# A TensorE sum over channels, taken in part by VectorE, in the normalisation of the conv branch

**Trace summary.** How to read it: one execution, slowest core, us unless ns; L and a number is a source line. 1 busy time by engine, 2 the same in 40 slices (tenths; PEclk the granted TensorE clock), 3 DMA queues, 4 the chain that set the end, 5 groups by cost and what they waited for, 6 DMA issues and landing times.

```text
span 2333.9 us, 32484 instructions
## 1 busy us (share of the span) xinstructions
PE 2270.8 (97%) x10958; PEld 1859.8 (80%) x10958; DVE 1524.9 (65%) x2913; ACT 1268.1 (54%) x2513; POOL 213.6 (9%) x357
## 2 busy tenths in 40 slices
PE   6999999999999999999999999999999989999997
PEld 5778778787888888887888887788788878888885
DVE  4766666666689999968556555465366564456665
ACT  4555555555567676666445555455345445555542
POOL 0001010100023343410000000000000000000000
PEclk9999999999999999999999999999999999999998
DMA  6643343344457767645665656465555545554452
GB/s 196 183 116 109 108 126 108 108 113 120 110 145 195 204 190 203 195 165 205 219 206 198 236 196 212 174 203 189 166 188 173 200 135 193 183 178 145 148 213 90
DMA packets 400615, 393.41 MB, mean 169 GB/s; under 512 B 15296, under 2 KB 284624, under 8 KB 398976
## 3 DMA queue, kind: packets, MB, share of 16 engines
q1 hardware_dynamic: 395968, 369.57, 50.7%
q0 software_dynamic: 4256, 20.38, 2.6%
q10 hardware_dynamic: 288, 2.10, 0.2%
HBM read 387.78 MB, written 4.21 MB: 168 GB/s over the span
## 4 chain that ended last, share of the span: by engine, by line
PE 91%; DVE 5%; ACT 2%; issue 1%; SPq 1%; DMA 1%; POOL 0%; DVEq 0%; ACTq 0%; POOLq 0%
PE pair L424 25%; PE pair L422 25%; PE pair L423 25%; PE RA L624 2%; PE RB L636 2%; PE RB L634 2%; DVE w_lo L402 1%; PE QA L1211 1%; PE RA L1227 1%; PE QA L480 1%; PE RB L628 1%; PE QB L1296 0%; PE QA L870 0%; SPq L370 0%; PE RA L1450 0%
## 5 line engine op out<-in xcount | busy, mean ns | idle before, releaser
L402 DVE TENSOR_TENSOR w_lo<-raw,w_hi 128x512 fp32r<-128x512 f32 x1376 | 927.6, 688 | 441.8 <-ACT w_hi L396 441.4
L396 ACT ACTIVATE w_hi<-raw 128x512 fp32r<-128x512 f32 x1376 | 841.9, 629 | 477.8 <-PE pair L424 468.3
L422 PE MATMUL pair<-w_hi,in_hi 128*128 128x512 f32 x2368 | 977.5, 413 | 11.8 <-DVE w_lo L402 7.4
L424 PE MATMUL pair<-w_hi,in_lo 128*128 128x512 f32 x2368 | 928.0, 392 | 0.0
L423 PE MATMUL pair<-w_lo,in_hi 128*128 128x512 f32 x2368 | 924.6, 390 | 0.0
L422 PEld LDWEIGHTS pair<-w_hi,in_hi 128*128 128x128 f32 x2368 | 446.8, 189 | 98.9 <-DVE w_lo L402 9.6
L424 PEld LDWEIGHTS pair<-w_hi,in_lo 128*128 128x128 f32 x2368 | 445.4, 188 | 95.9
L423 PEld LDWEIGHTS pair<-w_lo,in_hi 128*128 128x128 f32 x2368 | 447.4, 189 | 83.3 <-issue 4.8
L850 DVE SCALAR_TENSOR_TENSOR QB<-upad,cwl,QB 128x256 f32<-128x256 f32 x336 | 147.6, 482 | 0.0
L668 ACT ACTIVATE tri<-RB 128x512 f32<-128x512 f32 x96 | 54.2, 565 | 145.3 <-PE RB L636 145.3
L816 POOL TENSOR_TENSOR acc_p<-acc_p,tap 128x256 f32<-128x256 f32 x96 | 110.6, 1152 | 27.3 <-ACT tap L795 20.6
(11 more groups left out here) (372 smaller groups left out, 2090.4 us busy)
## 6 DMA issues: line engine op xcount, KB each, us to landing
raw<-in_w_in_dram SPq DMA_DIRECT2D x512, 256.0 KB, 3.5
raw<-in_w_in_dram SPq DMA_DIRECT2D x80, 1024.0 KB, 5.1
raw<-in_w_out_dram SPq DMA_DIRECT2D x48, 1024.0 KB, 4.9
raw<-in_w_kv_shared_dram SPq DMA_DIRECT2D x24, 1024.0 KB, 4.9
raw<-in_w_br_a_dram SPq DMA_DIRECT2D x16, 1024.0 KB, 4.9
raw<-in_w_br_b_dram SPq DMA_DIRECT2D x16, 1024.0 KB, 4.9
raw<-in_w_mem_kv_dram SPq DMA_DIRECT2D x16, 1024.0 KB, 4.9
raw<-in_w_ple_gate_dram SPq DMA_DIRECT2D x16, 1024.0 KB, 4.9
```

The source lines that it names most:

```text
L396: act.activation(w_hi[:, u % 2, q % UK], raw[:, u, q % UK], ACT.Copy).then_inc(hi_ready[u], 1)
L402: dve.tensor_tensor(w_lo[:, u % 2, q % UK], raw[:, u, q % UK], w_hi[:, u % 2, q % UK].bitcast(F32), ALU.subtract)\
L422: pe.matmul(o, xh, wh, start=(q == 0), stop=False)
L424: mm = pe.matmul(o, xl, wh, start=False, stop=(q == KC - 1))
```

**Timings so far.**

| | before |
|---|---|
| time, median of 3 runs | 2335.93 us |
| time of the profiled execution | 2335.7 us |
| its span in the trace | 2333.9 us |
| mean granted TensorE clock | 0.994 |
| busy: TensorE, VectorE, ScalarE, GpSimd | 97%, 65%, 54%, 9% |
| chain that ended last: TensorE, VectorE, ScalarE | 91%, 5%, 2% |

**Reference program.**

```python
def layernorm(x, g, b):
    mu = jnp.mean(xf, axis=-1, keepdims=True)
    var = jnp.mean(jnp.square(xf - mu), axis=-1, keepdims=True)
    y = (xf - mu) * lax.rsqrt(var + EPS)
    return y * g + b
...
    proj = h @ w_in[i]
...
    u = jax.nn.glu(glu_in, axis=-1)
    u = causal_depthwise_conv(u, w_dw[i]) + b_dw[i]
    u = jax.nn.silu(layernorm(u, ln_g[i], ln_b[i])) * jax.nn.silu(z_b)
    y_b = u @ w_br_b[i]
    gate_a, gate_b = jnp.split(jax.nn.sigmoid(gate_logits + b_gate[i]), N_BRANCHES, axis=-1)
    mixed = (gate_a * y_a + gate_b * y_b) @ w_out[i]
```

**Modification.** For the mean, VectorE sums each group of four channel chunks elementwise (a `tensor_reduce` that reads 128 x 1024 elements and writes 128 x 256), and TensorE makes one product with ones of each partial sum in place of four of the chunks. For the variance it does the same with ScalarE's squares. The partial sums of the mean lie in `sqb`, those of the variance in a new buffer of two slots, `parts`. The stages are put on other half steps: the mean's first product from half step 2 to 4, the centring from 7 to 13, the variance's products from 10 to 18, the square root from 18 to 25, and the scaling and all that follows it 6 half steps later. The same shift of 6 applies to the lines cut below.

```diff
--- before.py
+++ after.py
@@ -283,6 +283,7 @@
     sqb = sb("sqb", [P, 2, 4, S])
     mub = sb("mub", [P, S])
     rsb = sb("rsb", [P, S])
+    parts = sb("parts", [P, 2, S])
     spot[0] = at_s
     gat = sb("gat", [P, 2, TT, NB])
     mix = sb("mix", [P, TT, NB])
@@ -338,7 +339,7 @@
              "pool_taps", "u_summed", "u_ready", )
     s = {n: sem(n) for n in names}
     tap_done, x_done, x_ready, d_done, t_ready = (sem(n) for n in ("tap_done", "x_done", "x_ready", "d_done", "t_ready"))
-    for n in ("gb_tanh", "mean_ready", "centred", "squared", "var_done", 
+    for n in ("gb_tanh", "parts_summed", "mean_ready", "centred", "squared", "var_done", 
               "rstd_ready", "ln_scaled", "ln_affine", "ln_tanh", "ln_silu", "ln_gated", "ub_hi_done", "ub_lo_done",
               "gat_loaded0", "gat_loaded1", "mix_ready", "mem_loaded0", "mem_loaded1", "vec_loaded", "heads_done",
               "heads_taken", "mo_summed", "mo_scaled", "ms_ready", "ms_rms", "x_added",
@@ -1089,76 +1090,85 @@
 
     def norm_b_pe(pe, at):
         at -= LN0
-        if 2 <= at < 6:
-            c = at - 2
-            for j in range(4 * c, 4 * c + 4):
-                mm = pe.matmul(QA[:, 0:S], ones, ub[:, j], start=(j == 0), stop=(j == KC - 1))
+        if 4 <= at < 12 and at % 2 == 0:
+            c = (at - 4) // 2
+            pe.wait_ge(s["parts_summed"], c + 1)
+            mm = pe.matmul(QA[:, 0:S], ones, sqb[:, 0, c], start=(c == 0), stop=(c == 3))
             if c == 3:
                 mm.then_inc(s["var_done"], 1)
-        if 10 <= at < 18 and at % 2 == 0:
-            c = (at - 10) // 2
-            pe.wait_ge(s["squared"], c + 1)
-            for n in range(4):
-                mm = pe.matmul(QB[:, 0:S], ones, sqb[:, c % 2, n], start=(c + n == 0), stop=(c == 3 and n == 3))
-            mm.then_inc(s["var_done"], 1)
+        if 18 <= at < 26 and at % 2 == 0:
+            c = (at - 18) // 2
+            pe.wait_ge(s["parts_summed"], 4 + c + 1)
+            pe.matmul(QB[:, 0:S], ones, parts[:, c % 2], start=(c == 0), stop=(c == 3)).then_inc(s["var_done"], 1)
 
     def norm_b_act(act, at):
         at -= LN0
-        if at == 6:
+        if at == 11:
             act.wait_ge(s["var_done"], 1)
             act.activation(mub[:, :], QA[:, 0:S], ACT.Copy, scale=1.0 / D).then_inc(s["mean_ready"], 1)
-        if 8 <= at < 16 and at % 2 == 0:
-            c = (at - 8) // 2
+        if 14 <= at < 22 and at % 2 == 0:
+            c = (at - 14) // 2
             act.wait_ge(s["centred"], c + 1)
-            reach(act, s["var_done"], c if c >= 2 else 0)
+            reach(act, s["parts_summed"], 4 + c - 1 if c >= 2 else 0)
             act.activation(sqb[:, c % 2], ub[:, 4 * c:4 * c + 4], ACT.Square).then_inc(s["squared"], 1)
-        if at == 18:
+        if at == 25:
             act.wait_ge(s["var_done"], 5)
             act.activation(rsb[:, :], QB[:, 0:S], ACT.Sqrt, scale=1.0 / D, bias=eps_col[:, :]).then_inc(s["mean_ready"], 1)
...
     def norm_b_dve(dve, at):
         at -= LN0
-        if 7 <= at < 15 and at % 2 == 1:
-            c = (at - 7) // 2
+        if 1 <= at < 9 and at % 2 == 1:
+            c = at // 2
+            dve.wait_ge(s["u_ready"], KC)
+            dve.tensor_reduce(sqb[:, 0, c], ub[:, 4 * c:4 * c + 4].rearrange("p k n -> p n k"), AX.X, ALU.add)\
+               .then_inc(s["parts_summed"], 1)
+        if 16 <= at < 24 and at % 2 == 0:
+            c = (at - 16) // 2
+            dve.wait_ge(s["squared"], c + 1)
+            reach(dve, s["var_done"], c if c >= 2 else 0)
+            dve.tensor_reduce(parts[:, c % 2], sqb[:, c % 2].rearrange("p k n -> p n k"), AX.X, ALU.add)\
+               .then_inc(s["parts_summed"], 1)
+        if 13 <= at < 21 and at % 2 == 1:
+            c = (at - 13) // 2
             dve.wait_ge(s["mean_ready"], 1)
             dve.tensor_tensor(ub[:, 4 * c:4 * c + 4], ub[:, 4 * c:4 * c + 4], row(mub[:, :]), ALU.subtract)\
                .then_inc(s["centred"], 1)
-        if at == 18:
+        if at == 25:
             dve.wait_ge(s["mean_ready"], 2)
             dve.reciprocal(rsb[:, :], rsb[:, :]).then_inc(s["rstd_ready"], 1)
-        if at >= 20 and (at - 20) % 8 == 0 and at < 20 + 32:
-            c = (at - 20) // 8
+        if at >= 26 and (at - 26) % 8 == 0 and at < 26 + 32:
+            c = (at - 26) // 8
...
```

More of the change, by code:

```diff
@@ L1091, in norm_b_pe @@
         at -= LN0
-        if 2 <= at < 6:
-            c = at - 2
-            for j in range(4 * c, 4 * c + 4):
-                mm = pe.matmul(QA[:, 0:S], ones, ub[:, j], start=(j == 0), stop=(j == KC - 1))
+        if 4 <= at < 12 and at % 2 == 0:
+            c = (at - 4) // 2
+            pe.wait_ge(s["parts_summed"], c + 1)
+            mm = pe.matmul(QA[:, 0:S], ones, sqb[:, 0, c], start=(c == 0), stop=(c == 3))
             if c == 3:
                 mm.then_inc(s["var_done"], 1)
-        if 10 <= at < 18 and at % 2 == 0:
-            c = (at - 10) // 2
-            pe.wait_ge(s["squared"], c + 1)
-            for n in range(4):
-                mm = pe.matmul(QB[:, 0:S], ones, sqb[:, c % 2, n], start=(c + n == 0), stop=(c == 3 and n == 3))
-            mm.then_inc(s["var_done"], 1)
+        if 18 <= at < 26 and at % 2 == 0:
+            c = (at - 18) // 2
+            pe.wait_ge(s["parts_summed"], 4 + c + 1)
+            pe.matmul(QB[:, 0:S], ones, parts[:, c % 2], start=(c == 0), stop=(c == 3)).then_inc(s["var_done"], 1)
     def norm_b_act(act, at):
         at -= LN0
-        if at == 6:
+        if at == 11:
             act.wait_ge(s["var_done"], 1)
             act.activation(mub[:, :], QA[:, 0:S], ACT.Copy, scale=1.0 / D).then_inc(s["mean_ready"], 1)
-        if 8 <= at < 16 and at % 2 == 0:
-            c = (at - 8) // 2
+        if 14 <= at < 22 and at % 2 == 0:
+            c = (at - 14) // 2
             act.wait_ge(s["centred"], c + 1)
-            reach(act, s["var_done"], c if c >= 2 else 0)
+            reach(act, s["parts_summed"], 4 + c - 1 if c >= 2 else 0)
             act.activation(sqb[:, c % 2], ub[:, 4 * c:4 * c + 4], ACT.Square).then_inc(s["squared"], 1)
-        if at == 18:
+        if at == 25:
             act.wait_ge(s["var_done"], 5)
             act.activation(rsb[:, :], QB[:, 0:S], ACT.Sqrt, scale=1.0 / D, bias=eps_col[:, :]).then_inc(s["mean_ready"], 1)
-        if at >= 22 and (at - 22) % 8 == 0 and at < 22 + 32:
-            c = (at - 22) // 8
+        if at >= 28 and (at - 28) % 8 == 0 and at < 28 + 32:
+            c = (at - 28) // 8
             act.wait_ge(s["ln_scaled"], c + 1)
@@ L1124, in norm_b_act @@
             ins.then_inc(s["ln_affine"], 1)
-        if at >= 24 and (at - 24) % 8 == 0 and at < 24 + 32:
-            c = (at - 24) // 8
+        if at >= 30 and (at - 30) % 8 == 0 and at < 30 + 32:
+            c = (at - 30) // 8
             act.wait_ge(s["ln_affine"], c + 1)
@@ L1129, in norm_b_act @@
             act.activation(sqb[:, c % 2], ub[:, 4 * c:4 * c + 4], ACT.Tanh, scale=0.5).then_inc(s["ln_tanh"], 1)
-        if at >= 30 and (at - 30) % 8 == 0 and at < 30 + 32:
-            c = (at - 30) // 8
+        if at >= 36 and (at - 36) % 8 == 0 and at < 36 + 32:
+            c = (at - 36) // 8
             act.wait_ge(s["ln_gated"], c + 1)
@@ L1149, in norm_b_dve @@
                .then_inc(s["ln_scaled"], 1)
-        if at >= 26 and (at - 26) % 8 == 0 and at < 26 + 32:
-            c = (at - 26) // 8
+        if at >= 32 and (at - 32) % 8 == 0 and at < 32 + 32:
+            c = (at - 32) // 8
             x = ub[:, 4 * c:4 * c + 4]
@@ L1154, in norm_b_dve @@
             dve.scalar_tensor_tensor(four(x), four(sqb[:, c % 2]), 1.0, four(x), ALU.add, ALU.mult).then_inc(s["ln_silu"], 1)
-        if at >= 28 and (at - 28) % 8 == 0 and at < 28 + 32:
-            c = (at - 28) // 8
+        if at >= 34 and (at - 34) % 8 == 0 and at < 34 + 32:
+            c = (at - 34) // 8
             x = ub[:, 4 * c:4 * c + 4]
@@ L1159, in norm_b_dve @@
             dve.tensor_tensor(x, x, zb[:, 4 * c:4 * c + 4], ALU.mult).then_inc(s["ln_gated"], 1)
-        if at >= 32 and (at - 32) % 8 == 0 and at < 32 + 32:
-            c = (at - 32) // 8
+        if at >= 38 and (at - 38) % 8 == 0 and at < 38 + 32:
+            c = (at - 38) // 8
             dve.wait_ge(s["ub_hi_done"], c + 1)
```

**Outcome.** Change in run time: +0.17%.

The changed kernel takes 2339.49 us (median of 20 runs, 2338.08 to 2341.28), the kernel before 2335.8 us (20 runs, 2334.1 to 2337.81). The ratio is 1.0017, with a 95% interval of 1.001 to 1.0024: 3.7 us slower. The interval lies above 1, so the loss is clear of the noise; its size lies within the 0.2% that the forecast counts as no change, though the interval reaches a little past that. The profiled execution after has a span of 2337.8 us, against 2333.9 us.

The account below looks back on a forecast made before the run. TensorE was taken to bound the kernel nearly everywhere; 10.3 us leave it, but its stop and VectorE's later work leave about 0.5 us of gain. Forecast 2336.5 us, range 2331 to 2342 us.

Parts of the forecast that it names:

- the main outcome: Whole kernel: the time stays within 0.2% of the kernel before, given a chance of 0.7.
- the mechanism: Normalisation and the stage after: almost all of the 10.3 us gain on TensorE is given back in two places.
- the length of a reduction: Each of eight VectorE reductions of 1,024 elements takes about 1.25 us, estimated from 0.69 us for 512; 10 us in all.
- the small rest: End of the stage after the normalisation: about 0.5 us of gain is left, which TensorE carries to the end.
- What leaves TensorE: Both sums: eight groups cost TensorE 13.7 us, a quarter (3.4 us) stays, so 10.3 us leave it.
- The stop at the mean: First product of the mean: TensorE stands some 5.5 us, as the first reduction comes behind the gate bias on VectorE.
- The stage behind it passes delays on: Stage after the normalisation: VectorE is the bound and starts 3.5 us later, 6 half steps or 4 us further on.
- The rival with the clock: Near 2342 us if the 5.5 us stop halves TensorE's clock or the reduction takes 2 us; slower had chance 0.2.

**Why the prediction was right, and its one term that was wrong.**

The prediction said that the change makes nearly no difference (2336.5 us, range 2331 to 2342 us), because what TensorE saves is given back in waits for VectorE. Measured: 2339.49 us against 2335.8 us, ratio 1.0017 (1.001 to 1.0024), 3.7 us slower. The range, the main outcome and the mechanism held; one term of the sum, the length of a reduction on VectorE, was mis-sized, and with it the sign of the small rest. The sum ends in a gain of about 0.5 us, near 2335.4 us; the forecast of 2336.5 us stands 1.1 us above it, and no term says why. That the measured time still lies in the range owes something to the range's width of 11 us.

**The main cause.** VectorE, not TensorE, sets the pace of this normalisation once it does the adding. Its eight reductions take 1.95 us each on average, 15.6 us together, and the first four cannot start before VectorE has served the bias of the gate logits, which stands ahead of them in its program and whose load it awaits until 6.2 us after the start of the last write of `ub`, the normalisation's input. So the scaling by the reciprocal deviation starts 37.7 us after the last write of `ub` instead of 28.5. The change put it six half steps later in the program, which are 4.1 us of the stream of weight products; the other 5.1 us are lost. The runs show it from two sides. With each reduction replaced by two contiguous additions of 1.1 us together, the kernel took 2335.53 us, level with the 2334.96 us of the kernel before in those runs; with the bias addition moved behind the reductions it took 2334.03 us. Either cure alone brings back the whole loss.

**What leaves TensorE.** The prediction took 10.3 us off TensorE, by count of the products at 1.71 us for eight. The count held: 48 product records fewer. TensorE's busy time fell by 6.2 us only, from 2270.8 to 2264.6 us. Part of the work that was left ran at half the clock; and with the variance's sums alone moved, at full clock, it fell by 4.0 us where the count gives 5.1. The saving brought no time, because the place where the products ran is followed by a stage that VectorE bounds (18.46 of 20 us busy from 1060 to 1080 us before the change, TensorE 17.14), and TensorE waited in their stead: 5.9 us at the first product of the mean and 3.9 us at those of the variance.

**The stop at the mean.** The prediction named a stop of about 5.5 us at the first product, because the first reduction stands behind the gate bias. Measured 5.9 us. The step held. What it made of it did not: it set the stop against the products saved and let the mean come about 0.5 us later than before. In the traces the first subtraction of the mean starts 19.0 us after the last write of `ub` and not 11.7, which is 7.3 us later, or 3.2 us beyond the six half steps that it was moved. Four reductions of 0.7 us more than forecast are 2.8 us of that.

**The length of a reduction: the failed term.** The prediction scaled a reduction of 512 contiguous elements (0.69 us) to 1.25 us for 1,024. This one took 1.95 us. It adds four values 1,024 bytes apart for each of 256 outputs, while the row it was scaled from takes the maxima of two contiguous runs. An elementwise operation on 1,024 contiguous values takes 1.22 us in the same trace, so the number of elements alone does not explain 1.95 us. Eight times 0.7 us are 5.6 us: the scaling was forecast at about 32.1 us after the last write of `ub` and came at 37.7. With additions of 1.1 us in place of the reductions it came at 32.8 us. The Trainium skill, in "VectorE: DVE Perf Modes", section "Rules for kernel authors", calls the reduction VectorE's slowest operation and advises to restructure where it is on the hot path. The advice is borne out here, with 1.95 us for the reduction against 1.1 us for the two additions; the rank is not, as the contiguous reduction of 512 elements took 0.69 us, no longer than an elementwise addition of 512 (0.68 us). In its perf-mode tier table the same page of the Trainium skill puts the reduction in the same tier as an elementwise operation on two float32 operands; this trace has 1.95 against 1.22 us there, so the tier alone does not give the time. The Trainium skill's page "SBUF — State Buffer" (the note on cachelines in section "Door 1: The DMA port swizzle (why `[64,N]` ≈ `[32,N]`)") says that an access which crosses to a new line of 16 bytes pays a penalty. That would fit reads 1,024 bytes apart, but no run here separates the distance of the reads from the number of outputs, or a sum from a maximum.

**The stage behind it passes delays on.** The prediction said that VectorE is the bound in the stage after, so that a later start there decides. This held in all six traces (before, changed, and four variants): the start of the scaling, brought to the same half step, and the end of the fourth block of gate logits move together to within 0.4 us.

**The rival with the clock.** The prediction's way to the slow side, near 2342 us, was that the stop halves TensorE's clock, or that the reduction takes 2 us. Both happened, and the time stayed 2.5 us below that. Of the two, the length of the reduction is what cost. The clock fell to 0.50 during the stop and was back between 1028 and 1030 us. It cost little on this path: between the arrival of the bias and the first subtraction of the mean VectorE stood idle for 0.38 us only, so a faster TensorE could have won no more than that there. That bound is read from the trace; no run kept the clock up by itself. Two runs speak against the stop and the clock as the cause. With additions in place of the reductions, the stop (5.4 us) and the slow clock (0.66 from 1020 to 1030 us) stayed, and the kernel was level with before; VectorE then waited 1.51 us for the mean, so the slow clock begins to count once VectorE's own work is short. With the variance's sums alone moved to VectorE there was no stop at the mean and the clock stayed at 1.0, and still the kernel took 2337.08 us, 2.1 us above the kernel before by the medians (ratio 0.9999 to 1.0018, so the times alone just leave room for no change) and 1.8 us later at the fourth block of gate logits in the trace.

**What to carry to other kernels.**

Before work is moved from the busiest engine to another, read which engine ends last in the stage right behind it: here 10.3 us of freed TensorE time turned into waits, because the helper engine was the bound there and got 15.6 us more to do. Price a reduction over a strided view from a row with that same view, or write it as contiguous elementwise additions (1.1 us against 1.95 us here). And look at what stands ahead of the new work in the helper's program order: a wait for an unrelated load, harmless before, became a stop of the main engine.

**What the runs showed of the hardware that was not expected.**

A sum of 128 x 1024 float32 values to 128 x 256, four values 1,024 bytes apart for each output, took 1.91 to 2.01 us on VectorE over all runs that have it, against 1.22 us for an elementwise operation on as many contiguous values and 0.69 us for a contiguous reduction (a maximum) of half as many.

TensorE's clock fell to 0.50 in a stop of 5.9 us in the changed kernel, and it also fell after a shorter one: with the bias addition moved behind the reductions, it was 0.55 from 1032 to 1034 us behind a stretch of 2 us without a product, the longest wait there being 2.5 us. With the variance's sums alone moved to VectorE, four waits of at most 1.5 us each left it at 1.0.
